# Delta rule on raw keys and queries in a hybrid decoder layer: norms as factors per token row, and the first unit by pairs of rows

**Profiler page.** One profiled execution on the slowest core, in us unless ns is written; L12 is line 12 of the kernel. 1 busy time (PEld: TensorE's weight loads), 2 busy tenths in 40 slices (PEclk: granted clock), 3 DMA queues, 4 the chain that ended last, 5 costly groups with the idle time before them and its releaser, 6 DMA issues.

```text
span 1098.6 us, 12586 instructions
## 1 busy us (share of the span) xinstructions
PE 1029.6 (94%) x4964; PEld 427.1 (39%) x4964; DVE 281.9 (26%) x664; ACT 168.1 (15%) x278; POOL 14.0 (1%) x34
## 2 busy tenths in 40 slices
PE   8999999999999999999999988888999898998987
PEld 6855665443434344443333232322333232222332
DVE  3655563512222232231212101111111111111111
ACT  3523255101000000001101000000000000000001
POOL 3001000000000000000000000000000000000000
PEclk9999999999999999999999999999999999999999
DMA  9568279799999999999999999999999999999996
GB/s 325 115 205 325 98 261 356 312 428 428 427 424 428 428 428 432 432 425 435 424 428 429 431 431 432 434 428 427 430 432 434 430 428 431 431 430 428 426 427 269
DMA packets 40170, 427.73 MB, mean 389 GB/s; under 512 B 8355, under 2 KB 10628, under 8 KB 20164
## 3 DMA queue, kind: packets, MB, share of 16 engines
q1 hardware_dynamic: 38868, 426.63, 93.2%
q10 hardware_dynamic: 1264, 0.56, 0.2%
HBM read 424.42 MB, written 2.75 MB: 389 GB/s over the span
## 4 chain that ended last, share of the span: by engine, by line
PE 49%; DMA 41%; DVE 6%; issue 2%; ACT 1%; POOL 0%; SPq 0%; DVEq 0%; ACTq 0%
DMA store<-in_w_gate_up_dram 24%; PE bank L2017 17%; DMA store<-in_w_down_dram 16%; PE bank L2067 13%; PE bank L1583 3%; PE bank L1576 3%; PE bank L1934 2%; PE bank L1668 2%; PE bank L1802 2%; PE bank L1997 1%; DVE flow L1433 1%; PE bank L2036 1%; DVE flow L1426 1%; ACT flow L896 1%; DVE flow L1431 1%
## 5 line engine op out<-in xcount | busy, mean ns | idle before, releaser
L2017 PE MATMUL bank<-store,flow 128*64 128x512 f32 x2048 | 452.3, 598 | 12.8 <-DMA store<-in_w_gate_up_dram 11.8
L2017 PEld LDWEIGHTS bank<-store,flow 128*64 128x64 f32 x2048 | 144.7, 138 | 315.1 <-issue 292.6
L2067 PE MATMUL bank<-store,flow 128*64 128x512 f32 x992 | 227.8, 610 | 36.9 <-DMA store<-in_w_down_dram 24.6
L1426 DVE TENSOR_SCALAR flow<-bank 128x512 f32<-128x512 f32 x32 | 22.1, 692 | 605.1 <-PE bank L2017 605.1
L2067 PEld LDWEIGHTS bank<-store,flow 128*64 128x64 f32 x992 | 73.2, 140 | 170.4 <-issue 141.3
L896 ACT ACTIVATE flow<-flow 128x512 f32<-128x512 f32 x32 | 20.2, 630 | 445.5 <-DVE flow L1426 445.5
L1943 PE MATMUL bank<-qkT 64*128 64x512 f32 x248 | 61.9, 616 | 0.0
L1576 PE MATMUL bank<-store 128*128 128x512 f32 x128 | 57.1, 594 | 0.0
L912 ACT COPY qkT<-bank 128x512 f32<-128x512 f32 x31 | 18.1, 585 | 206.5 <-PE bank L2067 206.5
L906 ACT COPY flow<-flow 128x512 f32 x30 | 33.7, 1124 | 22.2 <-DVE flow L1407 13.3
L1943 PEld LDWEIGHTS bank<-qkT 64*128 64x128 f32 x248 | 21.3, 186 | 40.1 <-issue 40.1
(11 more groups left out here) (331 smaller groups left out, 601.7 us busy)
## 6 DMA issues: line engine op xcount, KB each, us to landing
store<-in_w_gate_up_dram SPq DMA_DIRECT2D x38, 4096.0 KB, 26.9
store<-in_w_down_dram SPq DMA_DIRECT2D x60, 2048.0 KB, 18.9
store<-in_w_gate_up_dram SPq DMA_DIRECT2D x51, 2048.0 KB, 15.2
store<-in_w_in_dram SPq DMA_DIRECT2D x6, 2048.0 KB, 15.4
store<-in_w_out_dram SPq DMA_DIRECT2D x1, 4096.0 KB, 13.0
store<-in_w_down_dram SPq DMA_DIRECT2D x3, 1024.0 KB, 30.7
store<-in_w_in_dram SPq DMA_DIRECT2D x2, 1024.0 KB, 9.0
store<-in_w_gate_up_dram SPq DMA_DIRECT2D x2, 1024.0 KB, 6.4
```

The source lines that it names most:

```text
L1426: dve.tensor_scalar(gt, bank[4][:], LIMIT, None, ALU.min).then_inc(g_min, 1)
L2017: ins = mm(dst[SLOTS * hf:SLOTS * (hf + 1), :], rows[:, c:c + SLOTS], store[:, slot_at(j, odd) + c0:slot_at(j, odd) + c0 + 512], start=Fal ...
L2067: ins = mm(dst[SLOTS * hf:SLOTS * (hf + 1), :], turned[:, c:c + SLOTS], w[:, hf * 512:(hf + 1) * 512], start=f == 0, stop=f == KT - 1)
```

**Starting point.**

- timed runs: 1100.71 us (1100.02 to 1101.1)
- the profiled execution, its own time: 1100.37 us
- its span in the profile: 1098.6 us
- TensorE busy: 1029.6 us, 94%
- VectorE busy: 281.9 us, 26%
- ScalarE busy: 168.1 us, 15%
- GpSimd busy: 14.0 us, 1%
- HBM traffic over the span: 389 GB/s; from about 200 us on, 425 to 435
- waits of TensorE from 22 us to 222 us: 5, together 2.0 us
- granted TensorE clock: 1.00 in every 10 us stretch up to 220 us

**Reference program.**

```python
def _l2norm(x):
    return x * lax.rsqrt(jnp.sum(x * x, axis=-1, keepdims=True) + EPS)
...
    qkv = jax.nn.silu(_causal_dwconv(jnp.concatenate([qa, ka, va], axis=-1), conv_w)).astype(f32)
    qa = _l2norm(qa.reshape(b, s, GDN_HEADS, GDN_DK)) * (GDN_DK ** -0.5)
    ka = _l2norm(ka.reshape(b, s, GDN_HEADS, GDN_DK))
    beta = jax.nn.sigmoid(beta_l.astype(f32))
    g = -jnp.exp(a_log.astype(f32)) * jax.nn.softplus(alpha_l.astype(f32) + dt_bias.astype(f32))
    oa = _gated_deltanet(qa, ka, va, beta, g)
    oa = (oa * lax.rsqrt(jnp.mean(oa * oa, axis=-1, keepdims=True) + EPS) * gdn_norm_w.astype(f32)
          * jax.nn.silu(gate_a.astype(f32).reshape(b, s, GDN_HEADS, GDN_DV)))
...
    h = x + jnp.concatenate([oa, ob], axis=-1).astype(x.dtype) @ w_out
    return h + _moe(_rmsnorm(h, norm2_w), w_router, b_router, w_gate_up, b_gate_up, w_down, b_down)
```

**Modification.** The keys and queries are no longer multiplied by their inverse norms. The inverse norm of a key is folded, as half the logarithm of its sum of squares, into the terms of the decay exponents; that of a query becomes an addend in the mean of squares of the output norm. For this the sums are wanted per token row: each sum is now made by four products with 32 columns of ones, each into its own 32 rows of a bank, and VectorE picks one of 32 columns with a mask and adds up (`picked_sums`). The key sums are made after unit 3, the query sums after unit 6. ScalarE takes one logarithm of 8 columns in place of four of 512 and four exponentials. TensorE's wait after unit 7 falls away.

At the start the first 1 MB of input weights comes in two transfers, and unit 1 runs by pairs of row blocks (0 and 1 for both column halves, 2 and 3, then 4 to 7); the row factors of the input norm are spread after the first pair. One of four opening products on ones falls away, the transpose of the norm weights moves behind the first transposes of x, and unit 0 waits for each half of its input by itself.

```diff
         L2_SQ = [sc[:, 0], sc[:, 1], a1m[:, 2], a1m[:, 3]]
-        L2_BANK = [2, 3, 0, 1]
+        L2_BANK = [2, 2, 4, 4]
+        l2_picked = store[:, END:END + S]
...
             c0 = PIECES[0]
-            sp.dma_start(piece(0)[:, 0:4], win[:, 0:4, c0:c0 + 512]).then_inc(ld_first, 16)
+            sp.dma_start(piece(0)[:, 0:2], win[:, 0:2, c0:c0 + 512]).then_inc(ld_first, 16)
+            sp.dma_start(piece(0)[:, 2:4], win[:, 2:4, c0:c0 + 512]).then_inc(ld_second, 16)
             sp.dma_start(piece(0)[:, 4:], win[:, 4:, c0:c0 + 512]).then_inc(ld_win[0], 16)
...
-            act.wait_ge(ld_first, 16)
+            act.wait_ge(ld_second, 16)
             for dst, src in small:
...
             evac(3)
+            act.wait_ge(k_sums, 1)
+            Tally(act, k_logs).mark(act.activation(gd[:, 3], gd[:, 3], ACT.Ln, bias=col[:, 0:1]))
             silu(3)
...
-            act.wait_ge(g_ready, T)
+            act.wait_ge(k_folded, 2)
             da.mark(act.activation(gd[:, 2], gd[:, 4], ACT.Exp, scale=-1.0))
+            da.mark(act.activation(gd[:, 10], gd[:, 11], ACT.Exp))
             act.wait_ge(gap_ready, 1)
...
-            lr = Tally(act, l2_root)
-            for u in range(4):
-                act.wait_ge(l2_psum, u + 1)
-                q = u >= 2
-                st.mark(act.activation(a1m[:, u], bank[L2_BANK[u]][:], ACT.Ln, bias=col[:, 1:2] if q else col[:, 0:1],
-                                       scale=float(DK) if q else 1.0))
-            act.wait_ge(act_step, st.n)
-            for u in range(4):
-                lr.mark(act.activation(a1m[:, u], a1m[:, u], ACT.Exp, scale=-0.5))
             evac(6)
...
                         gdn.mark(act.activation(nrm[:, 6, 4 * a:4 * a + 4], nrm[:, 5, 4 * a:4 * a + 4],
-                                                ACT.Sqrt, bias=col[:, 0:1], scale=1.0 / DK))
+                                                ACT.Sqrt, scale=1.0 / DK))
                     elif s in ACT_STAGES:
...
             turned_x(1)
+            turned_x(2)
             rstd_diag(0)
-            turned_x(2)
             turned_x(3)
...
-            cr, l2 = Tally(dve, conv_ready), Tally(dve, l2_done)
+            cr = Tally(dve, conv_ready)
+            def picked_sums(first, dst):
+                dve.wait_ge(l2_psum, first + 2)
+                src = bank[L2_BANK[first]][:, P * first:P * first + S].rearrange("p (n i) -> p n i", i=N_EXP)
+                st.step(dve.tensor_tensor(l2_picked.rearrange("p (n i) -> p n i", i=N_EXP), src,
+                                          oh4[:, 0:N_EXP].unsqueeze(1).to_broadcast([P, T * HG, N_EXP]), ALU.mult))
+                return dve.reduce_sum(dst.rearrange("p t h -> p h t"),
+                                      l2_picked.rearrange("p (h t i) -> p h t i", h=HG, t=T), AX_X)
...
             st.step(dve.tensor_tensor(gd[:, 11], gd[:, 5], gd[:, 4], ALU.subtract))
+            dve.wait_ge(xnT_ready, 2)
+            Tally(dve, k_sums).mark(picked_sums(0, gd[:, 3]))
             convolve(3)
+            dve.wait_ge(k_logs, 1)
+            kf = Tally(dve, k_folded)
+            kf.mark(dve.scalar_tensor_tensor(out=gd[:, 4], in0=gd[:, 3], scalar=0.5, in1=gd[:, 4], op0=ALU.mult,
+                                             op1=ALU.add))
+            kf.step(dve.tensor_tensor(gd[:, 11], gd[:, 11], gd[:, 3], ALU.subtract))
             for t in range(T):
...
             convolve(6)
-            for u in range(4):
-                dve.wait_ge(l2_root, u + 1)
-                c0 = CONV_AT[u + 1]
-                v = conv[:, c0:c0 + 2, :].rearrange("p c s -> p (c s)")
-                l2.mark(dve.tensor_tensor(v, v, a1m[:, u], ALU.mult))
-            dve.wait_ge(dec_act, 5)
-            st.step(dve.tensor_tensor(gd[:, 10], gd[:, 2], gd[:, 7], ALU.mult))
+            Tally(dve, q_sums).step(picked_sums(2, gd[:, 9]))
+            st.step(dve.tensor_scalar(gd[:, 9], gd[:, 9], EPS, EPS * DK * DK, ALU.add, ALU.mult))
+            dve.wait_ge(dec_act, 6)
...
                         dve.wait_ge(gdn_act, ACT_DONE[t, "M"])
-                        gdn.mark(dve.reduce_sum(nrm[:, 5, 4 * t:4 * t + 4], heads(m["E"]), AX_X))
+                        sums = nrm[:, 5, 4 * t:4 * t + 4]
+                        st.step(dve.reduce_sum(sums, heads(m["E"]), AX_X))
+                        gdn.mark(dve.tensor_tensor(sums, sums, gd[:, 9, t], ALU.add))
                     elif s == "N":
...
             pe.wait_ge(consts, 2)
-            for _ in range(4):
+            for _ in range(3):
                 mm(bank[7][:, 0:S], ones[:], ones[:].unsqueeze(1).to_broadcast([P, 2, P]), start=True, stop=True)
...
             pe.wait_ge(consts, 9)
-            pe.wait_ge(ld_nrows, 32)
-            Tally(pe, w12_psum).mark(tp(bank[4][:, 0:2 * KT], nrows[:], ident[0:2 * KT, 0:2 * KT]))
             for i in range(2 * T):
+                if i == 1:
+                    pe.wait_ge(ld_nrows, 32)
+                    Tally(pe, w12_psum).mark(tp(bank[4][:, 0:2 * KT], nrows[:], ident[0:2 * KT, 0:2 * KT]))
                 t, q = divmod(i, 2)
...
                     pe.wait_ge(ld_ba, 16)
-                    pe.wait_ge(xnT_ready, 2)
                     for k in range(KT):
+                        if k % (KT // 2) == 0:
+                            pe.wait_ge(xnT_ready, 2 * k // KT + 1)
                         c = N_EXP * (k % 4)
...
                 pe.wait_ge(xT_ready, 2 * T - 1)
-                for q in range(2):
-                    if q:
+                for ks in ((0, 1), (2, 3), (4, 5, 6, 7)):
+                    if ks[0] == 2:
+                        pe.wait_ge(diag_ready, T)
+                        for t in range(T):
+                            ins = mm(bank[7][:, t * P:(t + 1) * P], ones[:], diag[t], start=True, stop=True)
+                        Tally(pe, row_psum).mark(ins)
+                        pe.wait_ge(ld_second, 16)
+                    elif ks[0] == 4:
                         pe.wait_ge(xT_ready, 2 * T)
...
                     for c in range(2):
-                        if (q, c) == (0, 1):
-                            pe.wait_ge(diag_ready, T)
-                            for t in range(T):
-                                ins = mm(bank[7][:, t * P:(t + 1) * P], ones[:], diag[t], start=True, stop=True)
-                            Tally(pe, row_psum).mark(ins)
-                        for k in range(4 * q, 4 * q + 4):
+                        for k in ks:
                             ins = mm(dst[:, c * S:(c + 1) * S], w[:, k, c * P:(c + 1) * P], xT[:, k, :],
...
             unit(3)
+            l2 = Tally(pe, l2_psum)
+            def l2_sum(u):
+                pe.wait_ge(l2_sq, u + 1)
+                squares = L2_SQ[u].rearrange("p (n b i) -> p n b i", b=4, i=N_EXP)
+                for b in range(4):
+                    ins = mm(bank[L2_BANK[u]][N_EXP * b:N_EXP * (b + 1), P * u:P * (u + 1)], ones[:, 0:N_EXP],
+                             squares[:, :, b, :], start=True, stop=True)
+                l2.mark(ins)
+            pe.wait_ge(ba_fold, 1)
+            l2_sum(0)
+            l2_sum(1)
             gr = Tally(pe, gcrow_psum)
...
                 gr.mark(mm(bank[t][:], ones[:], ug[:, t, :], start=True, stop=True))
-            l2 = Tally(pe, l2_psum)
-            def l2_sum(u):
-                if u >= 2:
-                    pe.wait_ge(gap_ready, u)
-                pe.wait_ge(l2_sq, u + 1)
-                l2.mark(mm(bank[L2_BANK[u]][:], ones[:], L2_SQ[u], start=True, stop=True))
             unit(4)
             unit(5)
-            l2_sum(0)
-            l2_sum(1)
+            unit(6)
+            pe.wait_ge(gap_ready, 1)
             l2_sum(2)
-            unit(6, cs=(0,))
             l2_sum(3)
-            unit(6, cs=(1,))
...
                         unit(a, range(KT // 2 if halved else 0, KT))
-                    if (kind, a) == ("z", 7):
-                        pe.wait_ge(l2_done, 4)
                     continue
...
                     if s == 1:
+                        pe.wait_ge(silu_ready, 4)
+                        pe.wait_ge(gap_ready, 3)
+                        pe.wait_ge(k_sums, 1)
                         product(X, kt, kt)
...
                         pe.wait_ge(silu_ready, 6)
+                        pe.wait_ge(q_sums, 1)
                         ins = flip(Z, vt)
...
                         product(X, m["G"], m["L"])
```

More of the change, by code:

```diff
@@ L220, in hybrid_layer @@
         junk = bias[:].rearrange("p h s -> p (h s)").rearrange("p (t d) -> p t d", t=T)
-        baT, fold = gate[:, 0, 0:S], nrm[:, 7, 16:16 + 2 * HG]
+        baT, fold = gate[:, 0, 0:S], oh4[:, 0:2 * HG]
         mix_gdn, mix_swa = conv[:, HG:2 * HG], conv[:, 2 * HG:3 * HG]
@@ L311, in hybrid_layer @@
         ld_win = [sem(f"ld_win{i}") for i in range(4)]
-        ld_first = sem("ld_first")
+        ld_first, ld_second = sem("ld_first"), sem("ld_second")
         ld_wout, ld_wr, ld_moe = sem("ld_wout"), sem("ld_wr"), sem("ld_moe")
@@ L331, in hybrid_layer @@
```

(8 more changed lines are left out.)

**Effect.** The kernel needs nearly the same time, 0.18% less.

The changed kernel took 1099.41 us (median of 20 runs, 1097.87 to 1102.9), beside 1101.47 us for the kernel before in 20 runs. The ratio is 0.9982, 95% interval 0.9974 to 0.9990: 2.0 us less, 1.1 to 2.9. The profiled execution took 1100.03 us, its span is 1098.3 us.

The account below looks back on a forecast made before the run. TensorE was taken as the limit in the first 200 us, the weight stream at about 430 GB/s after. Savings 2.2 + 0.2 + 0.3 - 0.1 = 2.6 us gave 1098.1 us, range 1096.7 to 1099.8.

Parts of the forecast that it names:

- The size of the new sums: Delta net's sums of squares on TensorE: eight half-width instructions in overlapping column groups, 0.3 us a sum, 1.2 us for four.
- The saving: TensorE ahead of the first expert block: four old sums of 3.43 us replaced by new ones, 2.2 us saved.
- That it passes to the end: Weight stream waits on full buffers until the first expert block releases them, so TensorE's earlier saving passes on nearly whole.
- 0.2 us for shorter waits later: TensorE's later waits: 0.2 us counted for their getting shorter.
- 0.1 us had been set aside: VectorE's picked sums ahead of the third convolution and the output norm's added step: perhaps 0.1 us cost in all.
- The earlier start is lost at the decay products: First unit might start 1 us earlier; most becomes a wait for gate values held by small loads; 0.3 us stays.
- the opening was taken for free: Opening products and moved transpose at the kernel's start: the prediction's sum holds no term for them.

**Why the prediction was right, and what it left out.**

**Forecast and outcome.** Forecast were 2.6 us less, measured 2.0: 0.18%, inside the range, but the smaller of the two likely outcomes (over 0.2% faster had a chance of 0.61, within 0.2% one of 0.32).

**Main cause.** The kernel became 2.0 us faster (ratio 0.9982, 0.9974 to 0.9990) because TensorE no longer makes four 128x512 sums of squares for the norms. The delta-rule part alone gave the same ratio, 0.9982. The four sums took 2.57 + 0.86 = 3.43 us of TensorE's chain before; their replacements, four groups of 32 output rows, take 0.57 us a pair, 1.14 us in all. From the decay products to the expert blocks the kernel took 169.0 us before and 167.0 us with the delta rule changed.

**The size of the new sums: right within 0.06 us.** The forecast was 0.3 us for a new sum, 1.2 us for four, drawn from unit 0's 32-row products, whose 16 instructions took 1.07 us; they take 1.14 us. The saving, 2.2 us forecast, is 3.43 - 1.14 = 2.3 us, and 2.0 us arrives. From the decay products (TensorE's first work on the gate values) to the delta net's first products it took 40.6 us before and 38.7 with the delta rule changed alone: 1.9 us. The four products of the decay rows, now right behind the new sums, take 1.92 us in the chain where they took 1.72; no run shows why. The Trainium skill, TensorEngine Tiling (Array Packing), section Key Properties, states that tiles "operate independently" and can load and multiply in parallel. This trace agrees: 16 instructions of 128 columns ended 0.65 us after the first began, where before four full-width ones of 512 columns, as many columns in all, took 1.88 us for a pair of sums.

**That it passes to the end: right.** The forecast took the weight stream to go on when the first expert block frees slots. In the nine profiles the part behind that moment took 903 to 905 us, whichever kernel it was, and the stream stood near 0 GB/s (3 to 16) as it began in each. That spread is as wide as the saving, so it is the timed runs that show the passing on: with the delta rule changed alone 2.0 us fewer up to the expert blocks, and 2.0 us fewer in all.

**0.2 us for shorter waits later: about 0.1.** Of TensorE's five waits one of 0.2 us, at 150 us, is gone in all four profiles with the new delta rule. The waits of 0.8, 0.5 (0.6 in one) and 0.2 us stand as before; the wait on the read-back inverses was 0.3 us before and 0.3 to 0.4 in three of the four, 0.6 in one. Together they make 1.97 us before and 1.87 with the delta rule changed alone. VectorE's picked sums (0.42 us for the product and 0.42 for the sum) brought no wait on TensorE; 0.1 us had been set aside for them and for the added step of the output norm.

**The earlier start is lost at the decay products: right on average, not in each execution.** The forecast was that the first unit starts 1 us earlier and 0.3 us of it stays, since the gate values wait for small loads. With the transfers and pairs alone the first unit started 1.0 us earlier, the decay products 0.2 us earlier, and the time was 0.9997 of before (0.9985 to 1.0008). Where the eight small loads land differs by execution: VectorE could go on at 20.62 and 21.98 us in the two profiles of the whole, at 21.71 us before. In the first of these the decay products came 1.4 us earlier without a wait, in the second no earlier, with a wait of 0.2 us. The forecast 0.3 us is what the ratio gives, though its interval holds zero.

**The step that failed: the opening was taken for free.** The forecast gave the smaller opening no term at all. Alone (three idle products instead of four, a transpose moved) it made the kernel 1.4 us slower (1.0013, 1.0003 to 1.0024). What goes with it in the profile is, first, a fall of TensorE's granted clock from 1.00 to 0.50 (from 2.4 to 1.2 GHz) in the router of the second 128 tokens, just after TensorE waited 0.8 us for a copy and while it ran products of 32 columns. The fall costs 9.4 - 6.6 = 2.8 us. It stood in three of the four profiles with the new opening and the waits left open, and in none of the four with the old opening. With the first unit and the opening changed and the router's waits filled by idle products it was absent, and the ratio 1.0007 in place of 1.0012; one of 12 runs took over 1103.1 us, where 6 of 11 did unfilled and 9 of 12 with the opening changed alone. But in that profile TensorE also came to its full speed later at the start (12 transposes in 2.82 us, 1.53 unfilled), so it doesn't show by itself that the filling kept the clock. The Trainium skill, TensorE: Matmul & The Clock Gate, section What's actually happening, states that a monitor sets the gate by how busy TensorE has been recently; by that rule the trace agrees in the place: the fall came where TensorE was busy for 1.98 of 2.5 us, less than in any other such stretch from 22.5 us on. It does not tell when: the kernel before was busy for 1.72 of 2.5 us there, with the same wait of 0.8 us and the same products, and kept 1.00, as four of the other profiles without filling did. Why an opening at 4 us bears on a fall at 187 us no run here shows. The records of the clock begin at 5.6 to 5.7 us in the four profiles with the new opening and open waits, at 4.6, 4.8, 5.0 and 6.2 us with the old, at 9.25 us in the filled one; the three falls are all among the first four.

The second thing is slower read-backs. In all three kernels with the new opening on the old delta rule, the filled one too, TensorE waited 0.88 or 0.89 us on the read-back inverses, 0.31 to 0.62 us in the other six profiles, and from the decay products to the router it took 0.9 to 1.3 us more than before, of which the decay products' start, 0.7 us earlier, gave back a part. The delta net's first products came at 66.3 to 66.4 us in these, and at 65.4 us or earlier or 66.8 us or later in the others, so it may be the moment at which the read-backs meet other transfers; no run moved that alone. How the 1.4 us divide between the clock and the read-backs stays open.

**What this did to the whole.** The parts alone add to -2.0 - 0.3 + 1.4 = -0.9 us; the whole gave -2.0 and, with the old opening, -2.3 (0.9979, 0.9970 to 0.9989). So the opening costs the whole about 0.3 us by the ratios, with more than 1 us not excluded. One of two profiles of the whole had the fall. That it falls less often there, because the delta rule moves the router 2 us earlier, fits but was not shown. Had the parts added up, the kernel would have been only 0.9 us faster, the far edge of the forecast's range counted from the 1100.71 us it set out from. That they did not was luck for the forecast, which had no term for the opening.

**What to carry to other kernels.**

Sums over partitions that are needed once per token need not be spread to all partitions: let the products write 32 rows each in four column groups and pick afterwards; the picking, 0.84 us of VectorE for each pair, brought no wait on TensorE here. A start won ahead of a small load is worth only what that load lets through, so follow the gate to the transfer it waits for before counting the start. And price what an edit does to the granted clock in the emptiest stretch of TensorE, by profiles of several executions: one profile of this change would have told of 0.3 us, the runs tell of 2.0.

**What the runs showed of the hardware that was not expected.**

The granted clock fell to 0.50 after a single wait of 0.8 us among products of 32 columns (the wait before that, 0.2 us, lay 29 us back), in the midst of a kernel whose TensorE is 94% busy, and work of 6.6 us took 9.4. Later falls (means of 0.86 to 0.98 over 25 us, several between 600 and 1000 us in both profiles) cost nothing that shows: the stream moved 422 to 437 GB/s in those stretches, as in the ones at 1.00. Taking one idle product from the first 5 us and moving a small transpose was followed by 1.4 us more at the end, in an interval that excludes zero. A read-back of 64 KB landed 2.2 us after its issue in one kernel and 3.2 us in one that differs only in that opening.
